# A GLU half copied by ScalarE into SBUF, three PSUM banks in turn, weights laid out by tile, and layer norm's result stored by granule

## The diff under test

- `gla` is emptied by ScalarE: a copy into a new SBUF tile `al`. VectorE's multiply is an element of its own, `GU`, which reads `al` and `sgl` and is put into the plan when 1400 columns of scans have gone by or when a buffer or the convolution needs it.
- The plan gives out banks 5, 6 and 7 to all jobs that ScalarE empties, the one used longest ago first; `cv` keeps 6 and 7, `ls`, `lb` and `co` keep 5, and from the layer norm on bank 5 is theirs alone.
- Multiplies of `co` are put into the plan at the next scan; `ls` too, `lb` stays deferred. In the w_conv_out stage the next gates come one output later.
- The first norm tiles are put between pieces of the first projections.
- w_in, w_conv_out, w_o and w_ffn_in arrive in DRAM cut into tiles, a partition's part of a tile in one run: 4 KB for the first two (512 B runs before), 16 KB for w_o, 8 KB for a half of a w_ffn_in slab.
- The layer norm's result is stored by granule of 128 tokens, 2 KB runs a partition (256 B before), and the `co` matmul reads its 512 columns as four runs of 128.

```diff
-        s += output(0) + output(1) + gate(0) + output(2) + gate(1) + output(3)
+        s += output(0) + output(1) + output(2) + gate(0) + output(3)
         if blk < 7:
             s.append(("CL", blk + 1))
-        s += gate(2) + gate(3)
+        s += gate(1) + gate(2) + gate(3)
...
+    pend6, pend5, pendg, stores, work = [], [], [], [], [0]
+    banks, holder, order = {}, {}, [5, 6, 7]
+
+    def flushg():
+        plan.append(("GU",) + pendg.pop(0)[0][1:])
 
     def flush6():
         job = pend6.pop(0)
+        if job[0] in ("gg", "gla"):
+            while len(pendg) > 1:
+                flushg()
         waiting = [x[0] for x in stores]
         if waiting.count("GS") > 1 or (job[0] == "cv" and "YS" in waiting) or job[0] == "gc":
             plan.extend(stores)
             stores.clear()
         plan.append(("E6", job))
-        if job[0] == "cv":
+        if job[0] == "gla":
+            pendg.append((job, work[0]))
+        elif job[0] == "cv":
...
     def flush5():
         job = pend5.pop(0)[0]
-        while job[0] == "gla" and ("gg",) + job[1:] in pend6:
-            flush6()
         while job[0] == "co" and ("gc", job[2], job[1]) in pend6:
             flush6()
         plan.append(("E5", job))
@@ -213,8 +220,10 @@
     def scanned(u):
 
         work[0] += nkeys(u)
-        while pend5 and (pend5[0][0][0] not in ("ls", "lb") or work[0] - pend5[0][1] >= 1400):
+        while pend5 and (pend5[0][0][0] != "lb" or work[0] - pend5[0][1] >= 1400):
             flush5()
+        while pendg and work[0] - pendg[0][1] >= 1400:
+            flushg()
...
+        if el in (("LL", 0), ("GL", 8)):
+            while pendg:
+                flushg()
+        if el == ("LL", 0):
+            order.remove(5)
...
-            if job[0] in ("gla", "ls", "lb", "co"):
+            if job[0] in ("ls", "lb", "co"):
                 while pend5:
                     flush5()
                 if job[0] == "lb":
                     plan.append(("LD", job[1]))
+                use = [5]
+            elif job[0] == "cv":
+                use = [6, 7]
             else:
-                keep = 0 if job[0] == "cv" or any(j[0] == "cv" for j in pend6) else 1
-                while len(pend6) > keep:
+                use = order[:1]
+            for b in use:
+                while holder.get(b) in pend6:
                     flush6()
-                if job[0] == "cv":
-                    while pend5:
-                        flush5()
+                holder[b] = job
+                if b in order:
+                    order.remove(b)
+                    order.append(b)
+            banks[job] = use[0]
+            if job[0] == "cv":
+                while any(j[0] in ("gg", "gla") and j[1] == job[1] and j[2] <= (4 if job[2] else 2) for j in pend6):
+                    flush6()
+                while any(x[0][1] == job[1] and x[0][2] <= (4 if job[2] else 2) for x in pendg):
+                    flushg()
         plan.append(el)
         if el[0] == "LS":
             stores.append(("LO", el[1]))
...
-    for el in proj_group(0):
+    first = proj_group(0)
+    for k, t in enumerate((5, 6)):
+        for el in first[4 * k:4 * k + 4] + norm_tile(t):
+            emit(el)
+    for el in first[8:]:
         emit(el)
     for s in range(3):
-        elems = [el for t in range(4 * s + 5, 4 * s + 9) for el in norm_tile(t)] + proj_group(s + 1)
+        elems = [el for t in range(max(7, 4 * s + 5), 4 * s + 9) for el in norm_tile(t)] + proj_group(s + 1)
...
@@ -453,11 +482,11 @@
 
     x = din("x", [SEQ, D])
     meta = din("meta", [NM, D])
-    w_in = din("w_in", [D, 7 * D])
-    w_conv_out = din("w_conv_out", [D, D])
+    w_in = din("w_in", [7 * KC, 128, KC * 128])
+    w_conv_out = din("w_conv_out", [KC, 128, KC * 128])
     w_attn_out = din("w_attn_out", [D, D])
-    w_o = din("w_o", [D, D])
-    w_ffn_in = din("w_ffn_in", [D, 2 * DFF])
+    w_o = din("w_o", [2, 128, KC * 512])
+    w_ffn_in = din("w_ffn_in", [FC // 2, 128, KC * 512])
...
-    ycs_d = dint("ycs_d", [4, 128, KC, 512], BF16)
+    ycs_d = dint("ycs_d", [4, 128, 4, KC, 128], BF16)
...
+    al = [sb("al%d" % i, [128, 512], F32, RG + 28672 + 2048 * i) for i in range(2)]
...
             if it[0] == "P" and it[2] == job_pieces(it[1]) - 1:
                 job = it[1]
-                if job[0] in ("gla", "ls", "lb", "co"):
-                    bk[job] = 5
-                    free_n[job] = n5
+                by_dve = job[0] in ("ls", "lb", "co")
+                use = [6, 7] if job[0] == "cv" else [bk[job]]
+                free_n[job] = [held[b] for b in use if b in held]
+                for b in use:
+                    held[b] = (ev5 if by_dve else ev6, ev_n[job])
...
-                    e.dma_start(out=wq[k][:], in_=wslab(w_in[:, c_lo:c_lo + 128])).then_inc(ld_wq, 16)
+                    e.dma_start(out=wq[k][:], in_=wtile(w_in, (2 + k) * KC + p)).then_inc(ld_wq, 16)
...
                     if k < 2:
-                        e.dma_start(out=slabview(wo_bf, k), in_=wslab(w_o[:, 512 * k:512 * k + 512])).then_inc(cast_f, 16)
+                        e.dma_start(out=wo_bf[k], in_=w_o[k]).then_inc(cast_f, 16)
                     else:
                         s, hf = (k - 2) // 2, k % 2
-                        e.dma_start(out=slabview(wffin_bf, s)[:, :, 256 * hf:256 * hf + 256],
-                                    in_=wslab(w_ffn_in[:, DFF * hf + 256 * s:DFF * hf + 256 * s + 256])).then_inc(cast_f, 16)
+                        e.dma_start(out=wffin_bf[s, :, 2048 * hf:2048 * hf + 2048],
+                                    in_=w_ffn_in[s, :, 2048 * hf:2048 * hf + 2048]).then_inc(cast_f, 16)
...
-                    e.wait_ge(f6_mm, NORM_MM if f < 10 else mm_n[("gt", f - 2, 3)])
-                    e.dma_start(out=gaw[f % 2][:], in_=wslab(w_in[:, 5 * D + 128 * f:5 * D + 128 * f + 128])).then_inc(ld_gw[f % 2], 16)
+                    if f < 10:
+                        e.wait_ge(gu_done, 5 * KC)
+                    else:
+                        e.wait_ge(f6_mm, mm_n[("gt", f - 2, 3)])
+                    e.dma_start(out=gaw[f % 2][:], in_=wtile(w_in, 5 * KC + f)).then_inc(ld_gw[f % 2], 16)
...
-                    elif jk == "gg":
-                        s = sg_slot[job]
-                        if sg_free[job] is not None:
-                            e.wait_ge(*sg_free[job])
-                        n = CG[job[2]][1] - CG[job[2]][0]
-                        e.activation(out=sgl[s][:, :n], in_=bank(bb)[:, :n], func=AF.Sigmoid).then_inc(ev6, 1)
+                    elif jk in ("gg", "gla"):
+                        _, c, cg = job
+                        m = 5 * c + cg
+                        if m >= 2:
+                            e.wait_ge(gu_done, m - 1)
+                        n = CG[cg][1] - CG[cg][0]
+                        if jk == "gg":
+                            e.activation(out=sgl[m % 2][:, :n], in_=bank(bb)[:, :n], func=AF.Sigmoid).then_inc(ev6, 1)
+                        else:
+                            e.activation(out=al[m % 2][:, :n], in_=bank(bb)[:, :n], func=AF.Copy).then_inc(ev6, 1)
...
-                    c0 = 128 * (G % 4)
-                    e.dma_start(out=ycs_d[G // 4, :, :, c0:c0 + 128], in_=yst[G % 2][:]).then_inc(st_ycs[G % 2], 16)
+                    e.dma_start(out=ycs_d[G // 4, :, G % 4, :, :], in_=yst[G % 2][:]).then_inc(st_ycs[G % 2], 16)
...
+                elif kind == "GU":
+                    c, cg = it[1], it[2]
+                    c0, c1 = CG[cg]
+                    m = 5 * c + cg
+                    if c >= 2 and cg == 0:
+                        e.wait_ge(f6_mm, mm_n[("cv", c - 2, 1)])
+                    e.wait_ge(ev6, ev_n[("gla", c, cg)])
+                    e.tensor_tensor(out=ubf[c % 2][:, 14 + c0:14 + c1], in0=al[m % 2][:, :c1 - c0],
+                                    in1=sgl[m % 2][:, :c1 - c0], op=ALU.mult).then_inc(gu_done, 1)
...
+                    if piece == 0:
+                        for fr in free_n[job]:
+                            e.wait_ge(*fr)
...
                             e.wait_ge(dg_done, c + 1)
-                            e.wait_ge(ev5, ev_n[("gla", c, 4 if hf else 2)])
+                            e.wait_ge(gu_done, 5 * c + (5 if hf else 3))
...
                         for kc in ks:
-                            ins = e.matmul(bank(bb)[:, :n], w[:, kc, ws], src[:, kc, us], start=kc == 0, stop=kc == KC - 1)
+                            moving = ycs[:, :, kc, :] if jk == "co" else src[:, kc, us]
+                            ins = e.matmul(bank(bb)[:, :n], w[:, kc, ws], moving, start=kc == 0, stop=kc == KC - 1)
...
+    def tiles(w, n):
+
+        return np.ascontiguousarray(f(w).reshape(KC, 128, -1, n).transpose(2, 1, 0, 3).reshape(-1, 128, KC * n))
+
+    wf = f(inputs["w_ffn_in"][0]).reshape(D, 2, FC // 2, 256).transpose(0, 2, 1, 3).reshape(D, 2 * DFF)
```

(96 more changed lines are left out.)

## What the kernel has to compute

```python
u = rms_norm(h, pre_mix_g)                    # L = 2064 rows
p = u @ w_in                                  # glu 2048, q k v 3072, gates 2048 columns
a, gate = split(p[..., :2048])
y = depthwise_conv(a * sigmoid(gate), 31 taps, causal) + dw_b
y_conv = silu(layer_norm(y)) @ w_conv_out
z = q @ k.T / 8                               # per block of 128 queries
sp = where(mask, softplus(z), 0)
att = exp(where(mask, z - reverse_cumsum(sp), -inf))   # stick breaking
y_attn = (att @ v) @ w_attn_out
mix = (g_conv * y_conv + g_attn * y_attn) @ w_o
h = h + rms_norm(mix, post_mix_g)
a, b = split(rms_norm(h, pre_ffn_g) @ w_ffn_in)        # d_ff = 2816
h = h + rms_norm((silu(a) * b) @ w_ffn_out, post_ffn_g)
```

## The kernel as it stood

| | before |
|---|---|
| median of 3 runs (lowest, highest) | 1963.91 us (1961.41, 1975.78) |
| time of the profiled execution | 1966.57 us |
| its span | 1964.8 us |
| busy over the span | PE 1503.8, DVE 1252.1, ACT 707.6, POOL 220.2 us |
| 182 to 705 us: DVE idle before instructions | 96.0 us |
| the 40 GLU sigmoids (L1045) | 20.5 us, a 128x512 one 0.59 us |
| the 40 GLU multiplies (L1230) | a 128x512 one 0.69 us |

### Its profile

The page is one execution under the profiler, slowest core; times in us unless marked ns, Lnnn a source line. Parts: engine busy times, 40 slices in busy tenths (PEclk is TensorE's granted clock), DMA queues, the critical chain, the costliest instruction groups (busy, mean ns, idle before and its releaser), DMA issues.

```text
span 1964.8 us, 28989 instructions; the slowest of 8 cores (1937.4 to 1964.8 us)
## 1 busy us (share of the span) xinstructions
PE 1503.8 (77%) x10334; PEld 706.1 (36%) x10472; DVE 1252.1 (64%) x961; ACT 707.6 (36%) x1101; POOL 220.2 (11%) x319
## 2 busy tenths in 40 slices
PE   3565768688788687576577878664898998989998
PEld 2323335244335243233233333322443444434443
DVE  2895889589999797789688888933432232232212
ACT  4542334244344344778585333301121121121111
POOL 3201000001000101223211010000121010000000
PEclk9777899799899899678888998887999999999999
DMA  6477797958796959778979799688776253352231
GB/s 153 100 109 85 98 130 118 122 84 128 112 142 104 147 89 169 149 145 148 186 144 147 168 193 202 141 245 288 214 221 180 108 193 107 115 198 94 102 113 43
DMA packets 488155, 281.58 MB, mean 143 GB/s; under 512 B 409280, under 2 KB 446272, under 8 KB 479312
## 3 DMA queue, kind: packets, MB, share of 16 engines
q1 hardware_dynamic: 353920, 199.49, 45.4%
q0 software_dynamic: 99024, 55.06, 20.9%
q10 hardware_dynamic: 35072, 25.18, 5.4%
HBM read 196.30 MB, written 55.57 MB: 128 GB/s over the span
## 4 chain that ended last, share of the span: by engine, by line
PE 51%; DMA 14%; issue 11%; DVE 10%; ACT 6%; SPq 4%; POOL 1%; ACTq 1%; DVEq 0%; POOLq 0%
PE pp L1482 13%; PE pp L1545 8%; PE pp L1528 7%; PE pp L1532 7%; PE pp L1427 5%; DVE om L1190 4%; SPq L797 4%; DMA aT<-aw 4%; PE pp L1504 3%; DMA ycs<-ycs_d 3%; DVE aw L1199 3%; PE pp L1364 3%; DMA h<-x 3%; PE pp L1384 2%; PE pp L1412 2%
## 5 line engine op out<-in xcount | busy, mean ns | idle before, releaser
L1190 DVE TENSOR_TENSOR_SCAN om<-om,ones 128x144 f32<-128x144 f32 (+15 forms) x256 | 618.1, 2446 | 30.8 <-ACT om L1014 30.7
L1014 ACT ACTIVATE om<-pp 128x832 f32<-128x832 f32 (+12 forms) x352 | 294.7, 840 | 520.3 <-PE pp L1364 287.8
L1199 DVE TENSOR_TENSOR aw<-om 128x144 bf16<-128x144 f32 (+15 forms) x256 | 321.3, 1297 | 25.0 <-DMA aT<-aw 24.8
L1313 DVE TENSOR_TENSOR hT<-pp,sl 128x512 bf16<-128x512 f32 x88 | 60.2, 690 | 238.1 <-PE pp L1532 211.8
L1528 PE MATMUL pp<-u2T,wsl 128*128 128x512 bf16 x688 | 173.7, 395 | 31.8 <-DVE hT L1313 28.9
L1482 PE MATMUL pp<-uT,wsl 128*128 128x512 bf16 (+1 forms) x614 | 135.8, 361 | 57.5 <-DVE ubf L1230 20.1
L1482 PE MATMUL pp<-uT,wq 128*128 128x512 bf16 (+1 forms) x550 | 142.8, 401 | 44.9 <-ACT ys L1065 14.2
L1532 PE MATMUL pp<-u2T,wsl 128*128 128x512 bf16 x690 | 169.2, 386 | 0.7
L1545 PE MATMUL pp<-wfo,hT 128*128 128x512 bf16 x691 | 151.9, 379 | 4.9 <-DVE hT L1313 4.2
L1155 ACT ACTIVATE sl<-pp 128x512 f32<-128x512 f32 x88 | 52.5, 597 | 268.9 <-PE pp L1528 268.9
L1384 PE MATMUL pp<-aT,vp 128*64 128x256 bf16 (+1 forms) x1280 | 89.5, 293 | 66.9 <-DMA aT<-aw 66.6
(11 more groups left out here) (106 smaller groups left out, 1618.6 us busy)
## 6 DMA issues: line engine op xcount, KB each, us to landing
wsl<-wffin_bf SPq DMA_DIRECT2D x44, 1024.0 KB, 5.7
wsl<-wo_bf SPq DMA_DIRECT2D x16, 1024.0 KB, 7.1
wffin_bf<-w_ffn_in POOLq DMA_DIRECT2D x22, 512.0 KB, 15.8
xt<-x SPq DMA_DIRECT2D x16, 512.0 KB, 6.3
y_d<-ys ACTq DMA_DIRECT2D x32, 256.0 KB, 6.1
gt_d<-sgt ACTq DMA_DIRECT2D x32, 256.0 KB, 4.9
yg<-y_d POOLq DMA_DIRECT2D x16, 512.0 KB, 6.1
ycs<-ycs_d POOLq DMA_DIRECT2D x8, 1024.0 KB, 7.6
```

The lines of the kernel that those rows point to most:

```text
L1014: e.activation(out=om[s][:, :, b + off:b + off + w], in_=ppv(n % 2)[:, :, 0:w], func=AF.Sigmoid, scale=-0.125).then_inc(om_done, 1)
L1190: e.tensor_tensor_scan(out=keys, data0=keys, data1=ones1[:, 0:1].to_broadcast([128, n]), initial=1.0, op0=ALU.mult, op1=ALU.mult).then_inc ...
L1199: e.tensor_tensor(out=aw[u % 3][:, h, b:E], in0=om[u % 3][:, h, b + 1:E + 1], in1=om[u % 3][:, h, b:E], op=ALU.subtract).then_inc(mu_done, 1)
L1313: e.tensor_tensor(out=hT[:, hc, :], in0=bank(2 * fi + 1)[:, :], in1=sl[fi][:], op=ALU.mult).then_inc(f_dve, 1)
```

## Forecast, written ahead of the run

The prediction took VectorE's busy time as the floor, with TensorE's handovers keeping some idle time. Gains of 40 + 10 + 10 + 10, less 10, made 60 us: 1964 to 1904 us, range 1868 to 1940 us.

## Measured

Slower: a run takes 0.55% more time than it did.

The change made the kernel a little slower: 1981.3 us median (1968.31 to 2080.44, 20 runs) against 1972.2 us (1955.03 to 2062.47, 20 runs) for the kernel before; the ratio is 1.0055 with a 95% interval of 1.0029 to 1.0080. Some executions, of the kernel before too, had the cores of one die at a lower granted clock and are the high ends of such ranges; the ratios leave them out.

A forecast was written before the change was run, and what follows sets the result against it.

The forecast's parts named there:

- The GLU repair: GLU stage, 182 to 705 us: of VectorE's 72.1 us idle before the GLU multiply, about 40 us should go.
- waits that only move: Whole kernel: a deduction of 10 us from the summed gains, for waits that shift elsewhere and do not vanish.
- Less DMA traffic: GLU stage: longer weight runs halve the converting queue, 10 us back from the first slab and 10 us of transpose waits.
- The w_conv_out stage: w_conv_out stage: shares perhaps 10 us gained with head and layer norm, by finer result stores and a third bank.
- sentence on the other side: Transposes and convolution banks set the pace, copies delay sigmoids, w_conv_out outputs wait for bank 5: about 1970 us; no separate chance.
- Head: Start of the kernel: shares perhaps 10 us gained with the layer norm and the w_conv_out stage.
- Entry to the layer norm: Layer norm after the convolution: shares perhaps 10 us gained with head and w_conv_out stage, by finer stores and a third bank.

## Afterwards

### Why the prediction was wrong

The prediction was 1904 us, faster by 60 us; the kernel came out slower by 0.55% (1.0029 to 1.0080). The main cause: two parts of the change cost about what the rest gives. With the order of the w_conv_out stage and the row layout of four weights put back, the rest of the change took 0.9851 (0.9810 to 0.9891) of the time before. By the median of the eight cores that is 34 us at the last matmul; the new order costs 14 to 23 us and the tile layout 9 to 18 us of them, by which kernel each is put into or taken out of. The step that moved the result most is the order: taken out of the kernel after, it alone turns 1.0055 into 0.9879 (0.9806 to 0.9951).

- **The GLU repair, 40 us: right in size.** The step said that VectorE stands 72.1 us before the GLU multiply, blocking the scans behind it, and that a copy by ScalarE and a later multiply bring back 40 us. With this part and the old order and rows, the stretch from the first GLU matmul to the last convolution matmul (the GLU stage) fell from 557.0 to 518.7 us, 38 us. VectorE's idle time in it, mean of the eight cores, fell by as much, from 85.0 to 46.3 us: 50.8 us less before the multiply, but the scans waited 26.2 us for the sigmoid of their scores, 10.3 us before. So the step's 40 us, less the sum's 10 us for waits that only move, were 51 less 16 us. Whether ScalarE's copies have a share in that was not isolated.
- **Less DMA traffic, 20 us gained in the GLU stage: this step failed.** It said that runs eight times as long cut the converting queue's share to a half, and that the transposes and the first slab come sooner. The share fell from 28.9% to 24.0% only. The GLU slabs' loads kept their packets of 256 B, since each fills half of a tile in SBUF, and the wait for the first slab went from 18.8 to 15.7 us. The w_ffn_in conversions got the long packets, an eighth in number, but 454 ns each instead of 65 ns on average. With the tile layout alone the stage grew by 13 us (570.0 against 557.0 us; ratio of the kernel 1.0105, 1.0007 to 1.0203), and with w_o and w_ffn_in alone in tiles by 15 us, so their conversions do it.

  What they do is seen in the packets of the trace, between 200 and 700 us: the w_ffn_in conversion's packets of 512 B, 59 ns each, became packets of 4096 B, 322 ns each, while the transposes' stayed at 256 B and 18 ns (medians). In the microseconds in which this conversion held at least a fifth of the 16 engines and any transpose moved, transposes moved 204 packets per us before, 81 with only w_o and w_ffn_in in tiles and 60 in the kernel after (mean of eight cores); without any converting load beside them, 530 to 550. In the kernel after with rows it was 181. One packet of each in turn on 16 engines would be 16 / (0.018 + 0.059) = 208 per us and 16 / (0.018 + 0.322) = 47 per us, an estimate from the medians. Such microseconds were 69 before, 54 with the two weights in tiles and 44 after. So the transposes do not lose more time in all: their mean time to landing in the stage is 6.3 us before and 6.3 us with the two weights in tiles. But a few get long: over 15 us take 3 to 4 of some 125 a core in the four kernels with rows and 6 to 9 in the four with tiles, and TensorE and VectorE wait for them (TensorE 27.4 us before, 38.2 us with the two weights in tiles). Nobody waits for the conversion itself until attention is over.

  The Trainium skill, "DMA: Bandwidth & Descriptors", section "Queues, rings and completion order", says that each DMA engine takes the queues in turn, one packet at a time; the drop from 204 to 60 agrees with it. The same page, section "Why small descriptors are slow (HBM only)", puts a fixed cost on every packet, which makes short ones dearer per byte; the trace agrees in direction, with 8.7 B/ns at 512 B (512 / 59) and 12.7 B/ns at 4096 B (4096 / 322).
- **The w_conv_out stage, part of 10 us gained: this step failed, and by the most.** The stage grew by 26.4 us, from 185.2 to 211.6 us. The prediction had the cause only in its sentence on the other side: three outputs in a row wait for bank 5. Put back alone, the order brings the stage to 186.6 us and the kernel to 0.9879 (0.9806 to 0.9951) of the time before; put into the kernel before, it makes the stage 206.6 us. How it costs is seen in the plan: an output's multiply goes to VectorE before the next output may start, since both use bank 5. That rule is the same in both kernels. With a gate between, scans or differences fall between the matmul and its multiply; without one, the multiply stands right behind and VectorE idles until the matmul is done. Of the 32 multiplies, 11 had no scan or difference between before, 16 have none now. On the slowest core VectorE's wait for that matmul went from 27.2 to 41.3 us and TensorE's for the bank from 19.6 us in 14 waits to 26.8 us in 21. Over the eight cores VectorE's idle time in the stage went from 27.1 to 46.1 us, and to 42.2 us with the new order alone in the kernel before. The gates put behind the last output were to cover the load of `ycs`, the layer norm's result that these matmuls read; TensorE's wait for it did not fall (17.5 us before, 17.2 us after, mean of eight cores).
- **Head: some 12 us gained, where a part of 10 us was given.** The first GLU matmul came at 164.8 instead of 176.9 us; with the tile layout alone at 169.2 us, with all but layout and order at 169.9 us.
- **Entry to the layer norm: part of the same 10 us gained; it lost.** From the last convolution matmul to the first silu it took 45.9 instead of 37.1 us by the medians of the borders; core by core the median is 42.0 instead of 35.1 us. The layer norm's first load waits for the last store of the convolution's result. That store starts 5.5 us behind the last convolution matmul (4.1 us before) and lands after 12.8 us (6.8 us before, medians of the cores); on the slowest core it took 17.1 us, and TensorE waited 17.0 us once for the layer norm's first copy. Beside it run three loads of the next pair's weights: they start 0.3 us before to 0.8 us behind it now, 1.5 to 3.2 us behind it in the kernel before. With rows and old order the store still lands after 10.0 us only; with the tiles alone in the kernel before, after 6.8 us. So the new plan costs here by itself, and the tiles beside it add to it. None of this was taken out alone.
- **The slowest core: not thought of.** The sum was one for all cores. The median core ends 1.8 us sooner in the profiled execution; over the executions behind the ratios it ends at 1954 us on average, against 1950 us over eight executions of the kernel before, and the slowest lies 25 us above it, 14 us before. The distance is wider with the new order in each of three pairs: 25 against 13 us, 31 against 19 us with the weights in rows, 17.5 against 14 us in the kernel before (two executions). The order is not its only source, as the tiles alone in the kernel before have 24 us. In the profiled executions w_conv_out took 200.3 to 228.4 us by core after and 182.5 to 190.1 us with the old order; so a cost of 26 us in the median is 38 us in the core that counts (190.2 us before and 228.4 us after on the two slowest cores).

Whether the layer norm granules or the third bank have an effect of their own stays open: they were never taken out alone, and neither was the copy by ScalarE.

### What to carry to other kernels

Longer DMA runs are not free when another queue carries what the engines wait for: here a background transfer with longer packets left single transposes waiting longer, so look at whose packets the critical transfer shares the engines with before merging runs, and check on both sides of a load whether its runs get longer at all. Two jobs in a row in one PSUM bank tie the reader's next instruction to the second matmul; keep other work between them, even if that costs cover for a load (two banks for them were not tried here). And where cores differ, judge a change by the stage times of all cores, and then by how far the slowest lies from the median.

### What the runs showed of the hardware

- Transposes beside a converting DRAM-to-DRAM load (w_ffn_in, at least a fifth of the engines) moved at 173 to 204 packets per us with 512 B packets in the load (four kernels) and at 60 to 81 with 4096 B packets (four kernels), against 530 to 550 with no converting load beside them.
- A converting load gets less from longer runs than its packet count suggests: the 49152 packets of 256 B, 41 ns each, of the weight loads other than the GLU slabs became 6144 of 2048 B, 173 ns each (medians; the size is that of the bfloat16 side). That is about half the time per byte (0.16 and 0.084 ns), and the time did not fall to an eighth.
- The loads of the GLU slabs, in 4 KB runs in DRAM but in 256 B runs in their SBUF tile, had 1024 packets of 256 B each, the same as with 512 B runs in DRAM.
- The w_conv_out stage is steady over the cores with one order (182 to 194 us in the five kernels that have it) and scatters with the other (192 to 228 us in three kernels), with the same instructions.
